# The tail of a one-core decoder step: GpSimd makes the first gate unit's low half, three tiles of the last expert's rows are placed and added while the pair rows load, and the ends of the rows come in another order

## The chip, the cores and the metric

One core of one Trainium2 chip runs the whole program. The metric is the device time of one execution in microseconds (us). The kernel before takes 607.81 us, the median of three runs (607.52 to 608.54).

The engines are written as the profile writes them: PE is TensorE, DVE is VectorE, ACT is ScalarE, POOL is GpSimd, SP is the engine that issues most DMAs. PEld is a weight load of PE.

## The reference, cut to what matters

One layer over 576 tokens (512 of a prompt, 64 of eight samples) of 1024 channels, all in float32:

```python
h = x + mixers(rms_norm(x)) @ w_out
# hierarchical MoE: top group of 4, then top 2 of its 4 experts; 16 experts of width 512
for e in range(16):
    y += combine[:, e:e+1] * ((silu(xf @ w_gate[e]) * (xf @ w_up[e])) @ w_down[e])
h = h + y
gate = sigmoid(rms_norm(h, norm_ple_g) @ w_ple_gate)
h = h + (p @ w_ple_proj) * gate
return rms_norm(h, norm_final_g)
```

The change lies behind the last expert: the sum of each token's two expert rows, the gate, and the last norm.

## The kernel before, in words

**Rows and tiles.** The tokens lie in five tiles of rows, t = 0 to 4; the first four have 128 rows and the last has 64. `H` holds the residual rows on chip.

**Weights.** They come in units of 1 MB (128 partitions by 2048 words) into six slots of `raw`. A float32 product is made of three passes, so each unit is cut in two: ACT copies it to a rounded `hi` (`split_high`), and another engine makes `lo = raw - hi` (`split_low`). `hi` and `lo` have three slots each. PE multiplies in threes: hi by hi, hi by lo, lo by hi (lines 2088 to 2090). Nearly all `lo` halves are made by DVE (line 1443); POOL makes seven (line 698), six early ones and the third gate unit's. The four units of the gate are `N_GATE` to `N_GATE + 3`.

**Experts.** Step by step an expert's rows are gathered, multiplied, and scattered by POOL with an indirect DMA to `pairs` in DRAM, two rows for each token (`scatter`, line 891). A second list of rows that would not fit an expert's 128 places ("spill") is worked on beside it and scattered with one more indirect DMA (line 922). The last expert's rows are not scattered. ACT and DVE cut its result from PSUM into `last_hi` and `last_lo`, and PE places them by a product with a one-hot matrix, `last_hot` (`last_product`, line 2646; DVE builds `last_hot` in `last_rows`, line 1857).

**Behind the experts.** When both scatters have landed, POOL sets `pairs_full` with a memset, and SP loads the pair rows, the first tile in two halves of columns and the others whole. For each tile DVE adds the placed rows of the last expert (`last_add`, line 1966) and then the two loaded pair rows, weighted (`combine`, lines 1974 and 1976; for tile 0 in halves, `head`, lines 2027 and 2029), multiplies with a gain (line 1986; 2032 for tile 0), and PE turns the rows (`gate_rows`, `head_rows`). ACT and DVE cut the turned rows in `hi` and `lo` (`normed_high`, `normed_low`), and PE multiplies with the gate's units (`gate_part`). While PE waits for the pair rows it runs products that nobody reads (`keep_clock`, line 2107).

**The end.** The gate's outputs come in eleven pieces (`GATE_OUT`). For each, ACT takes the sigmoid and DVE multiplies and adds (`gated`); ACT squares, POOL makes the root, and the two halves of a row tile are scaled: the left half by ACT (`left_norm`), the right one by DVE (`right_norm`). SP then stores the tile. The tiles end in the order of `FINISH`: 4, 0, 1, 2, 3.

**What sets the order.** Nothing is scheduled by a tool: each engine's work stands in the code in the order in which it runs, and semaphores tie the engines. `lo_dve` and `lo_pool` count the `lo` halves made by DVE and POOL, `hi_done` those by ACT; `last_ps` counts tiles that PE has placed, `res_act` and `res_dve` the copies out of PSUM, `lists_in` tells PE that `last_hot` is complete. PE's part between the last expert and the first gate product reads:

```python
last_product(0)
last_product(1)
keep_clock(bank[4], 18)
pe.wait_ge(head_norm, 1)
```

and DVE's part ahead of it:

```python
last_step(STEPS - 1)
last_members()
last_rows()
split_low(N_GATE)
split_low(N_GATE + 1)
for half in range(2):
    last_low(half)
```

## Time and profile before

| what | before |
|---|---|
| median of three runs | 607.81 us (607.52 to 608.54) |
| the profiled execution | 610.51 us |
| its span | 608.7 us |
| granted PE clock, mean | 0.983 |
| PE busy | 581.8 us (96%) |
| DVE busy | 499.9 us (82%) |
| ACT busy | 357.4 us (59%) |
| POOL busy | 198.9 us (33%) |
| chain that ended last | PE 79%, DVE 10%, DMA 3%, POOL 2%, ACT 2% |

The span is the time from the first to the last event that the profiler saw; 1.8 us of the profiled execution lie around it. Stretches are named by their place in the span: the last expert ends at about 527 us, the first gate product starts at 539.94 us, the last one ends at about 600 us, and the rest is the last norm and the stores. Busy shares are means over stages with different limits, so the stage from 515 us on is read by itself, by its order of time.

### The profile page before, as it was taken

How to read it: one execution, taken by the hardware profiler on the slowest of the kernel's cores; microseconds unless marked ns; L12 is line 12 of the kernel's file. 1: busy time of each engine (PE TensorE's matmuls, PEld its weight loads, DVE VectorE, ACT ScalarE, POOL GpSimd, SP SyncE). 2: the span in 40 equal slices, each digit the busy share in tenths (PEclk: the TensorE clock that was granted, in tenths of full speed). 3: DMA queues.
4: the chain of work that ended last, by engine and by line, in shares of the span. 5: the costliest groups of instructions: out<-in, count | busy, mean ns of one | idle time of the engine just before them, and what ended most of it. 6: DMA issues, size and time to landing. Idle time of an engine off the chain costs nothing.

```text
span 608.7 us, 9398 instructions
## 1 busy us (share of the span) xinstructions
PE 581.8 (96%) x3247; PEld 486.5 (80%) x3247; DVE 499.9 (82%) x561; ACT 357.4 (59%) x378; POOL 198.9 (33%) x224
## 2 busy tenths in 40 slices
PE   6799999999999899999999999999999999889994
PEld 4799987987887687788888888888888888677783
DVE  5678997998644766999999999999999986878576
ACT  6541444234635626787777778777877775623256
POOL 8154863997200010134213312312221311221123
PEclk9799999999999789999999999999999999999998
DMA  9979120206342527899999999999999986770004
GB/s 232 274 220 335 67 72 1 70 22 220 120 166 89 172 62 259 284 350 394 395 385 384 371 390 375 384 385 394 392 356 378 400 319 222 275 298 1 1 0 155
DMA packets 74919, 147.19 MB, mean 242 GB/s; under 512 B 10012, under 2 KB 21884, under 8 KB 74431
## 3 DMA queue, kind: packets, MB, share of 16 engines
q1 hardware_dynamic: 68133, 132.69, 61.4%
q0 software_dynamic: 5008, 9.55, 4.2%
q10 hardware_dynamic: 1746, 4.53, 2.2%
q8 instruction: 20, 0.33, 0.2%
q14 instruction: 12, 0.10, 0.0%
HBM read 140.70 MB, written 14.00 MB: 254 GB/s over the span
## 4 chain that ended last, share of the span: by engine, by line
PE 79%; DVE 10%; DMA 3%; POOL 2%; ACT 2%; issue 2%; SPq 0%; POOLq 0%; ACTq 0%; DVEq 0%
PE pair L2088 21%; PE pair L2090 20%; PE pair L2089 20%; PE pair L2164 7%; PE pair L2112 3%; DVE pair L1506 2%; DMA h<-in_x_sample 2%; PE pair L2152 1%; PE pair L2097 1%; PE pair L2098 1%; PE pair L2481 1%; DMA raw<-pairs 1%; DMA pairs<-wide,conv 1%; DVE act L1436 1%; POOL lo L698 1%
## 5 line engine op out<-in xcount | busy, mean ns | idle before, releaser
L1443 DVE TENSOR_TENSOR lo<-raw,hi 128x2048 fp32r<-128x2048 f32 x104 | 235.6, 2290 | 44.6 <-ACT hi L997 43.7
L997 ACT ACTIVATE hi<-raw 128x2048 fp32r<-128x2048 f32 (+1 forms) x114 | 214.9, 1902 | 52.8 <-PE pair L2090 32.8
L2088 PE MATMUL pair<-hi,act 128*128 128x512 f32 (+1 forms) x580 | 232.6, 401 | 0.8 <-issue 0.5
L2090 PE MATMUL pair<-hi,act 128*128 128x512 f32 (+1 forms) x580 | 225.9, 390 | 0.0
L2089 PE MATMUL pair<-lo,act 128*128 128x512 f32 (+1 forms) x580 | 225.9, 389 | 0.0
L2088 PEld LDWEIGHTS pair<-hi,act 128*128 128x128 f32 (+1 forms) x580 | 109.3, 188 | 28.9 <-DVE lo L1443 3.4
L2090 PEld LDWEIGHTS pair<-hi,act 128*128 128x128 f32 (+1 forms) x580 | 109.1, 188 | 23.9
L2089 PEld LDWEIGHTS pair<-lo,act 128*128 128x128 f32 (+1 forms) x580 | 109.5, 189 | 20.9
L997 ACT ACTIVATE act<-pair 128x1024 fp32r<-128x1024 f32 (+3 forms) x50 | 37.8, 772 | 63.8 <-PE pair L2112 38.4
L891 POOL DMA_INDIRECT pairs<-two,few x15 | 38.5, 2565 | 104.7 <-DVE two L1800 97.3
L1506 DVE SCALAR_TENSOR_TENSOR pair<-conv,vecs,pair 128x512 f32<-128x512 f32 x104 | 69.5, 745 | 0.0
L2164 PE MATMUL pair<-act,hi 128*128 128x288 f32 x352 | 61.2, 296 | 0.0
L2164 PEld LDWEIGHTS pair<-act,hi 128*128 128x128 f32 x352 | 51.9, 189 | 0.1
L880 POOL COPY few<-vecs 128x1 uint32 (+1 forms) x15 | 9.0, 598 | 106.6 <-PE pair L2112 97.2
L698 POOL TENSOR_TENSOR lo<-raw,hi 128x2048 fp32r<-128x2048 f32 x7 | 32.3, 4612 | 20.3 <-ACT hi L997 20.3
L2164 PE MATMUL pair<-act,lo 128*128 128x288 f32 x176 | 37.7, 296 | 0.0
L2164 PEld LDWEIGHTS pair<-act,lo 128*128 128x128 f32 x176 | 28.4, 189 | 0.0
L2112 PE MATMUL pair<-ident,two 128*128 128x128 f32 (+1 forms) x200 | 25.4, 269 | 0.8 <-DVE two L1986 0.8
L740 POOL TENSOR_TENSOR two<-conv,vecs 128x992 f32<-128x992 f32 x8 | 17.3, 2192 | 26.4 <-DVE conv L1481 19.6
L2112 PEld LDWEIGHTS pair<-ident,two 128*128 128x128 f32 (+1 forms) x200 | 22.5, 141 | 4.2 <-issue 1.4
L1787 DVE TENSOR_TENSOR act<-pair,act 128x1024 fp32r<-128x1024 f32 x16 | 19.4, 1215 | 4.3 <-ACT act L997 4.3
L1010 ACT ACTIVATE work<-h 128x1024 f32<-128x1024 f32 (+1 forms) x10 | 10.6, 1056 | 20.9 <-DVE h L1610 10.2
(301 smaller groups left out, 594.6 us busy)
## 6 DMA issues: line engine op xcount, KB each, us to landing
raw<-in_w_exp_gate SPq DMA_DIRECT2D x32, 1024.0 KB, 11.4
raw<-in_w_exp_up SPq DMA_DIRECT2D x32, 1024.0 KB, 11.3
raw<-in_w_exp_down SPq DMA_DIRECT2D x32, 1024.0 KB, 12.5
h<-in_x_prompt SPq DMA_DIRECT2D x8, 512.0 KB, 7.1
raw<-in_w_in SPq DMA_DIRECT2D x8, 512.0 KB, 7.5
raw<-in_w_in SPq DMA_DIRECT2D x4, 1024.0 KB, 9.1
raw<-in_w_out SPq DMA_DIRECT2D x4, 1024.0 KB, 7.9
raw<-in_w_ple_gate SPq DMA_DIRECT2D x4, 1024.0 KB, 8.6
```

The costliest lines, as they stand in the source:

```text
L698: nc.gpsimd.tensor_tensor(lo[:, n % SPLIT, :], raw[:, n % RAW, :], hi[:, n % SPLIT, :].bitcast(F32), ALU.subtract).then_inc(lo_pool, 1)
L740: nc.gpsimd.tensor_tensor(sam_rows[q % 2].rearrange("p (s n k) -> p s n k", s=SEQS, n=DEC_SEQ), windows(b, i), vecs[:, b, 0:WIDTH].unsquee ...
L891: nc.gpsimd.indirect_dma_start(pairs, bass.IndirectOffsetOnAxis(sidx[:, :], 0), res, None, bounds_check=last_pair, oob_is_err=False).then_ ...
L997: return nc.scalar.activation(out_, in_, ACT.Copy)
L1443: nc.vector.tensor_tensor(lo[:, n % SPLIT, :], raw[:, n % RAW, :], hi[:, n % SPLIT, :].bitcast(F32), ALU.subtract).then_inc(lo_dve, 1)
L1506: nc.vector.scalar_tensor_tensor(out=to, in0=src, scalar=w, in1=conv_acc[k % 2], op0=ALU.mult, op1=ALU.add).then_inc(acc, 1)
L1787: nc.vector.tensor_tensor(xlo, pair[1][:, :].rearrange("p (c n) -> p c n", c=DC), xhi.bitcast(F32), ALU.subtract).then_inc(g_lo, 1)
L2088: mm(out_, x_hi, w_hi, start=start, stop=False)
L2089: mm(out_, x_hi, w_lo, start=False, stop=False)
L2090: return mm(out_, x_lo, w_hi, start=False, stop=stop)
L2112: ins = tr(to[:, c * P:c * P + r], src[0:r, c * P:(c + 1) * P], ident[0:r, 0:r])
L2164: ins = mm(outs[s], w[:, c, cols], x[:, c, s * HALF:(s + 1) * HALF], start=(c == 0 and w is w_hi and x is ahi), stop=(c == DC - 1 and last))
```

## The change

It does ten things, all from the last expert on. The names are those above.

1. The `lo` half of the first gate unit (`N_GATE`) is made by POOL behind its spill scatter, no longer by DVE. SP's load of the pair rows of tile 2 waits for POOL's count instead of DVE's.
2. `spill_res` is copied out of PSUM by ACT, ahead of ACT's `hi` half of `N_GATE`, no longer by DVE.
3. In the last step DVE copies the result of the step before (`result`) ahead of `hidden_low`, and makes the `lo` half of `N_GATE - 1` behind both.
4. SP itself waits for the scatters; POOL's memset between them goes (it stays for a branch that this input does not take).
5. PE places the last expert's rows of tile 2 ahead of the head, between 6 and 9 `keep_clock` products that were 18.
6. DVE adds the placed rows of tiles 0, 1 and 2 (`last_add`) one behind the other ahead of the head, and not ahead of each tile's own pair rows. They no longer wait for themselves; a new count, `row_add`, takes the place of `pair_add`.
7. `last_product(2)` leaves the place between the two halves of the first gate product.
8. ACT issues the load of the last norm's gain behind `normed_high(2)`, not ahead of the head.
9. At the end ACT takes the sigmoids of pieces 9 and 10 earlier, and DVE `gated(7)` to `gated(10)` earlier than the right halves.
10. The left half of the third tile to end is scaled by DVE (`left_scale`) and not by ACT.

```diff
+VECTOR_LEFT = 2
+LAST_ADD = [1, 2, 3, 7, 9]
+PAIR_ADD = [4, 5, 6, 8, 10]
...
             for n in range(N_GATE + 2, N_UNITS):
                 load_unit(n)
-            sp.wait_ge(pairs_full, 1)
+            sp.wait_ge(scattered, 16 * (STEPS - 1))
+            sp.wait_ge(spill_out, 32)
...
             for t in range(1, TILES):
-                if t >= 2:
-                    sp.wait_ge(*low_done(N_GATE + t - 2))
+                sp.wait_ge(*low_done(N_GATE + t - 2))
...
-                sp.wait_ge(y_left, i + 1)
+                sp.wait_ge(y_left, i + 1 if i < VECTOR_LEFT else i)
...
@@ gpsimd
-            g.wait_ge(spill_dve, SP_RES)
+            g.wait_ge(spill_act, SP_RES)
             nc.gpsimd.indirect_dma_start(pairs.rearrange("n (j d) -> (n j) d", j=LANES),
...
+            split_low(N_GATE)
...
-            g.wait_ge(scattered, 16 * (STEPS - 1))
-            g.wait_ge(spill_out, 32)
-            nc.gpsimd.memset(token[:, 1:2], 0.0).then_inc(pairs_full, 1)
+                nc.gpsimd.memset(token[:, 1:2], 0.0).then_inc(pairs_full, 1)
             split_low(N_GATE + 2)
@@ scalar
                 result(step_unit(e0, 5), e0 - 1)
+                act.wait_ge(spill_pe, SP_DOWN)
+                copy(spill_res, bank[2][:, 0:2 * P]).then_inc(spill_act, 1)
...
             normed_high(2, GATE)
+            load_final_gain()
             gate_sigmoid(1)
...
             gate_sigmoid(8)
             right_square(7)
+            gate_sigmoid(9)
             left_norm(1)
-            gate_sigmoid(9)
+            gate_sigmoid(10)
             right_square(8)
-            left_norm(2)
-            gate_sigmoid(10)
             right_square(9)
             right_square(10)
@@ vector
                 split_low(N_GATE - 2)
+                result(step_unit(e0, 5), e0 - 1)
+                hidden_low(e0)
                 split_low(N_GATE - 1)
-                hidden_low(e0)
-                result(step_unit(e0, 5), e0 - 1)
-                v.wait_ge(spill_pe, SP_DOWN)
-                nc.vector.tensor_copy(spill_res, bank[2][:, 0:2 * P]).then_inc(spill_dve, 1)
...
             last_rows()
-            split_low(N_GATE)
             split_low(N_GATE + 1)
...
             def combine(t):
-                last_add(t)
+                if t > 2:
+                    last_add(t)
                 v.wait_ge(pair_in[t], 16)
+                v.wait_ge(row_add, LAST_ADD[t])
...
+            def left_scale(i):
+                t = FINISH[i]
+                at = H[0:rows(t), t, 0:C]
+                v.wait_ge(norm_done, 3 * TILES + t + 1)
+                v.wait_ge(final_root, i + 1)
+                link(nc.vector.tensor_scalar(at, at, rs[0:rows(t), FINAL, t:t + 1], None, ALU.mult))
...
-            last_add(0)
+            for t in range(3):
+                last_add(t)
+            v.wait_ge(row_add, LAST_ADD[2])
             v.wait_ge(gain_in, 48)
...
             gated(6)
+            gated(7)
             right_norm(0)
-            gated(7)
+            gated(8)
             right_norm(1)
-            gated(8)
-            right_norm(2)
             gated(9)
             gated(10)
+            left_scale(VECTOR_LEFT)
+            right_norm(2)
             right_norm(3)
             right_norm(4)
@@ tensor
             last_product(0)
             last_product(1)
-            keep_clock(bank[4], 18)
+            keep_clock(bank[4], 6)
+            pe.wait_ge(row_add, LAST_ADD[0])
+            last_product(2)
+            keep_clock(bank[4], 9)
+            pe.wait_ge(row_add, LAST_ADD[2])
             pe.wait_ge(head_norm, 1)
...
             pe.wait_ge(xt_lo, TILES + 1)
-            last_product(2)
             gate_part(0, 1).then_inc(s_ps, 1)
+            pe.wait_ge(row_add, LAST_ADD[1])
             gate_rows(1)
```

The rows below show in what order the instructions of an engine stand in the built program; no time is in them.

First POOL, from the last step's scatter on, before; `pairs<-two,few` is that scatter, `pairs<-wide,conv` the spill scatter:

```order
L891 DMA pairs<-two,few 1152x1024 [waits res_act,res_dve,sidx_set,x_in0]
L922 DMA pairs<-wide,conv 4608x256 [waits spill_dve]
L933 TENSOR_LOAD conv [waits jobs_done]
L933 ISA x2
L934 COMPARE_AND_BRANCH
```

and now:

```order
L895 DMA pairs<-two,few 1152x1024 [waits res_act,res_dve,sidx_set,x_in0]
L926 DMA pairs<-wide,conv 4608x256 [waits spill_act]
L702 TENSOR_TENSOR lo<-raw,hi 128x2048 [waits pe_unit,hi_done]
L938 TENSOR_LOAD conv [waits jobs_done]
L938 ISA x2
L939 COMPARE_AND_BRANCH
```

The subtraction `lo<-raw,hi`, which is the first gate unit's low half, now stands directly behind the spill scatter, ahead of POOL's next read of the job count.

Next DVE behind the last step, before; `act<-place,conv` is `last_rows`, `lo<-raw,hi` a low half, and `act<-pair,act` the two `last_low`:

```order
L1851 TENSOR_TENSOR conv<-conv 128x5
L1857 TENSOR_SCALAR act<-place,conv 128x64 [waits dve]
L1857 TENSOR_SCALAR act<-place,conv 128x64 x8
L1443 TENSOR_TENSOR lo<-raw,hi 128x2048 [waits dve,pe_unit,hi_done]
L1443 TENSOR_TENSOR lo<-raw,hi 128x2048 [waits pe_unit,hi_done]
L1866 TENSOR_TENSOR act<-pair,act 128x4x128 [waits res_act] x2
```

and now:

```order
L1856 TENSOR_TENSOR conv<-conv 128x5
L1862 TENSOR_SCALAR act<-place,conv 128x64 [waits dve]
L1862 TENSOR_SCALAR act<-place,conv 128x64 x8
L1450 TENSOR_TENSOR lo<-raw,hi 128x2048 [waits dve,pe_unit,hi_done]
L1871 TENSOR_TENSOR act<-pair,act 128x4x128 [waits res_act] x2
```

One of the two low halves between `last_rows` and `last_low` is gone from DVE.

Last DVE around the head, before; `h<-pair,conv,h` is a `last_add`, `h<-raw,vecs,h` adds a pair row, and `act<-pair,act` are the low halves of the turned rows:

```order
L1966 SCALAR_TENSOR_TENSOR h<-pair,conv,h 128x1024 [waits last_ps]
L2027 SCALAR_TENSOR_TENSOR h<-raw,vecs,h 128x512 [waits head_in,gain_in,dve]
L2029 SCALAR_TENSOR_TENSOR h<-raw,vecs,h 128x512 [waits dve]
L2032 TENSOR_TENSOR two<-h,gain 128x512 [waits head_add]
L2027 SCALAR_TENSOR_TENSOR h<-raw,vecs,h 128x512 [waits pair_in0]
L2029 SCALAR_TENSOR_TENSOR h<-raw,vecs,h 128x512 [waits dve]
L2032 TENSOR_TENSOR two<-h,gain 128x512 [waits pair_add]
L2040 TENSOR_TENSOR act<-pair,act 128x4x128 [waits head_hi]
L2043 TENSOR_TENSOR act<-pair,act 128x4x128 [waits xt_hi]
L1966 SCALAR_TENSOR_TENSOR h<-pair,conv,h 128x1024 [waits last_ps]
L1974 SCALAR_TENSOR_TENSOR h<-raw,vecs,h 128x1024 [waits pair_in1,dve]
L1976 SCALAR_TENSOR_TENSOR h<-raw,vecs,h 128x1024 [waits dve]
```

and now:

```order
L1970 SCALAR_TENSOR_TENSOR h<-pair,conv,h 128x1024 [waits last_ps] x3
L2041 SCALAR_TENSOR_TENSOR h<-raw,vecs,h 128x512 [waits head_in,gain_in,row_add]
L2043 SCALAR_TENSOR_TENSOR h<-raw,vecs,h 128x512 [waits dve]
L2046 TENSOR_TENSOR two<-h,gain 128x512 [waits head_add]
L2041 SCALAR_TENSOR_TENSOR h<-raw,vecs,h 128x512 [waits pair_in0]
L2043 SCALAR_TENSOR_TENSOR h<-raw,vecs,h 128x512 [waits dve]
L2046 TENSOR_TENSOR two<-h,gain 128x512 [waits row_add]
L2056 TENSOR_TENSOR act<-pair,act 128x4x128 [waits head_hi]
L2059 TENSOR_TENSOR act<-pair,act 128x4x128 [waits xt_hi]
L1980 SCALAR_TENSOR_TENSOR h<-raw,vecs,h 128x1024 [waits row_add,pair_in1]
L1982 SCALAR_TENSOR_TENSOR h<-raw,vecs,h 128x1024 [waits dve]
```

Three `last_add` stand ahead of the first pair row where one stood, and the one ahead of tile 1's pair rows is gone (tile 2's too, further on).

## Rows read from the trace of the kernel before

**Rows 1.** Chain of waits, 515 to 609 us: start, us, what.
```profile
523.50 5.30 DMA pairs<-wide,conv
529.04 5.58 DMA raw<-pairs
```
**Rows 2.** Timeline of DVE: start, us, engine, line, operation, out<-in, count, idle before.
```profile
520.76 0.68 DVE L1800 COPY two<-pair 128x512 f32<-128x512 f32 x1
...
523.06 1.56 DVE L1857 TENSOR_SCALAR act<-place,conv 128x64 fp32r<-128x64 f32 x9
524.85 4.49 DVE L1443 TENSOR_TENSOR lo<-raw,hi 128x2048 fp32r<-128x2048 f32 x2 [0.23 <-PE pair L2090]
529.26 1.28 DVE L1866 TENSOR_TENSOR act<-pair,act 128x512 fp32r<-128x512 f32 x2
531.13 1.28 DVE L1966 SCALAR_TENSOR_TENSOR h<-pair,conv,h 128x1024 f32<-128x1024 f32 x1 [0.59 <-PE pair L2646]
534.75 0.76 DVE L2027 SCALAR_TENSOR_TENSOR h<-raw,vecs,h 128x512 f32<-128x512 f32 x1 [2.33 <-DMA raw<-pairs]
...
600.85 0.75 DVE L2019 SCALAR_TENSOR_TENSOR h<-h,rs,work 128x512 f32<-128x512 f32 x1 [0.44 <-POOL rs L966]
```
**Rows 3.** Timeline of ACT behind the last expert.
```profile
519.70 0.59 ACT L997 ACTIVATE two<-pair 128x512 f32<-128x512 f32 x1
...
527.39 1.08 ACT L997 ACTIVATE act<-pair 128x512 fp32r<-128x512 f32 x2 [0.75 <-PE pair L2090]
528.41 1.91 ACT L997 ACTIVATE hi<-raw 128x2048 fp32r<-128x2048 f32 x1
```
**Rows 4.** Timeline of PE, from the spill's last product to tile 1's gate.
```profile
519.19 1.93 PE L2539 MATMUL pair<-raw,wide 128*32 128x256 f32 x32
...
530.00 2.02 PE L2646 MATMUL pair<-act 128*128 128x512 f32 x6 [0.98 <-DVE act L1866]
531.86 4.18 PE L2107 MATMUL pair<-ident 128*128 128x128 f32 x36
...
539.94 0.47 PE L2088 MATMUL pair<-hi,act 128*128 128x512 f32 x1
...
542.77 1.07 PE L2646 MATMUL pair<-act 128*128 128x512 f32 x4
...
551.45 1.20 PE L2646 MATMUL pair<-act 128*128 128x512 f32 x4 [1.13 <-DVE act L1436]
```
**Rows 5.** Timeline of POOL behind the last expert.
```profile
522.23 0.97 POOL L891 DMA_INDIRECT pairs<-two,few  x1 [16.50 <-DVE two L1800]
523.50 0.99 POOL L922 DMA_INDIRECT pairs<-wide,conv  x1 [0.31 <-issue]
...
530.41 4.55 POOL L698 TENSOR_TENSOR lo<-raw,hi 128x2048 fp32r<-128x2048 f32 x1 [1.40 <-ACT hi L997]
```
**Rows 6.** Timelines of POOL and DVE, two places where both work on SBUF.
```profile
115.94 2.19 POOL L740 TENSOR_TENSOR two<-conv,vecs 128x992 f32<-128x992 f32 x1
116.00 2.15 DVE L1567 SCALAR_TENSOR_TENSOR shift<-mv,lr 128x5 f32<-128x5 f32 x1
...
302.08 2.29 DVE L1443 TENSOR_TENSOR lo<-raw,hi 128x2048 fp32r<-128x2048 f32 x1 [0.36 <-ACT hi L997]
302.50 2.75 POOL L891 DMA_INDIRECT pairs<-two,few  x1 [6.52 <-DVE two L1800]
```
**Rows 7.** Windows: length, busy by engine, granted PE clock, DMA share, GB/s.
```profile
17.00:18.00 1.00, 0.00 (x0) 0.00 (x0) 1.00 (x1) 1.00 (x3) 0.90 (x2) 1.00 0.97 243
18.00:19.00 1.00, 0.73 (x7) 0.76 (x8) 1.00 (x2) 0.93 (x2) 0.00 (x0) 0.66 1.18 305
...
25.00:26.00 1.00, 1.00 (x9) 1.00 (x9) 0.48 (x1) 0.49 (x1) 0.00 (x0) 0.93 0.93 280
```
**Rows 8.** Windows of the last stores, one tile and the last two.
```profile
600.50:602.00 1.50, 0.00 (x0) 0.00 (x0) 1.12 (x3) 1.50 (x4) 1.00 (x3) 1.00 0.86 350
605.00:608.00 3.00, 0.00 (x0) 0.00 (x0) 0.47 (x1) 0.50 (x1) 0.00 (x0) 0.57 0.87 350
```

More of the change, by code:

```diff
@@ L110 @@
 SP_LIST, SP_ROWS, SP_GATE, SP_UP, SP_INNER, SP_DOWN = range(1, 7)
-SP_ROWS_SB, SP_SILU, SP_INNER_SB = range(1, 4)
+SP_ROWS_SB, SP_SILU, SP_INNER_SB, SP_RES = range(1, 5)
 GENERAL = 6 + 1 + OVERFLOW_MAX + 6
-SP_PICKED, SP_LISTED, SP_MUL, SP_RES = range(TILES, TILES + 4)
+SP_PICKED, SP_LISTED, SP_MUL = range(TILES, TILES + 3)
 def expert_at(s):
@@ L1305, in _, with load_final_gain @@
             split_high(N_GATE + 2)
-            src = a["norm_final_g"].rearrange("(o d) -> o d", o=1)
-            act.dma_start(gain_final[:, :], src.to_broadcast([P, D])).then_inc(final_gain_in, 16)
+            def load_final_gain():
+                src = a["norm_final_g"].rearrange("(o d) -> o d", o=1)
+                act.dma_start(gain_final[:, :], src.to_broadcast([P, D])).then_inc(final_gain_in, 16)
             def gate_square(t):
@@ L1965, in last_add @@
                 v.wait_ge(last_ps, t + 1)
-                link(nc.vector.scalar_tensor_tensor(out=H[0:r, t, :], in0=pair[t % 2][0:r, :], scalar=last_w[0:r, t:t + 1],
-                                                    in1=H[0:r, t, :], op0=ALU.mult, op1=ALU.add))
+                nc.vector.scalar_tensor_tensor(out=H[0:r, t, :], in0=pair[t % 2][0:r, :], scalar=last_w[0:r, t:t + 1],
+                                               in1=H[0:r, t, :], op0=ALU.mult, op1=ALU.add).then_inc(row_add, 1)
             def combine(t):
                 r = rows(t)
-                last_add(t)
+                if t > 2:
+                    last_add(t)
                 v.wait_ge(pair_in[t], 16)
+                v.wait_ge(row_add, LAST_ADD[t])
                 link(nc.vector.scalar_tensor_tensor(out=H[0:r, t, :], in0=pair_rows[t][0:r, 0:D], scalar=w1[0:r, t:t + 1],
@@ L1976, in combine @@
                 nc.vector.scalar_tensor_tensor(out=H[0:r, t, :], in0=pair_rows[t][0:r, D:2 * D], scalar=w2[0:r, t:t + 1],
-                                               in1=H[0:r, t, :], op0=ALU.mult, op1=ALU.add).then_inc(pair_add, 1)
+                                               in1=H[0:r, t, :], op0=ALU.mult, op1=ALU.add).then_inc(row_add, 1)
             def gained(t):
@@ L2020, in right_norm, with head @@
                                                in1=gain_final[0:r, C:], op0=ALU.mult, op1=ALU.mult).then_inc(y_sb, 1)
-            def head(half_of, arrived, added, made):
+            def left_scale(i):
[4 more added lines that the diff above has]
+                link(nc.vector.tensor_scalar(at, at, rs[0:rows(t), FINAL, t:t + 1], None, ALU.mult))
+            def head(half_of, arrived, added, count, made):
                 row = two[:, half_of]
```

21 lines of the change are left out of this document (11 added, 10 removed).

## The prediction, made before the change was timed

> **What bounds the kernel now.** I read the page's shares first, then the chain of waits from the last expert on, then the engines' timelines for the same stretch, since shares over the whole span say nothing of a tail. The reader is to see four things.
>
> First, the scatters are on the path: the spill scatter is issued at 523.50 and lands 5.30 us later, the pair rows are then loaded from 529.04 and land 5.58 us later, at 534.62 [rows 1]. DVE had nothing to do for 2.33 us and starts the head at 534.75 [rows 2]. I call that start H; the first gate product follows 5.19 us behind it, at 539.94 [rows 4].
>
> Second, DVE comes late once more behind it. PE waits 1.13 us for a low half that DVE has just made, and places tile 3 at 551.45 [rows 4]. From there PE works nearly without a break to 600 us, so what is won or lost ahead of 551 us shifts all the rest by as much.
>
> Third, H hangs on the load alone: the last `last_low` ends at 530.54, which I call L, and the only `last_add` ahead of the head ends at 532.41 [rows 2], 2.2 us before the rows are there.
>
> Fourth, POOL and DVE get in each other's way where both read SBUF. A DVE operation on five words per partition, with two inputs in SBUF, starts 0.06 us behind a two-input operation of POOL (2.19 us), takes 2.15 us and ends when that one does [rows 6]. The other way round, a scatter issued 0.42 us behind the start of a DVE low half takes 2.75 us, ending 0.88 us behind that low half; the one issued beside small operations took 0.97 [rows 5, 6]. So each waits for the other's instruction to end.
>
> **The change part by part.** The sum is made against the profiled execution, 610.51 us with 1.8 us around its span of 608.7. It is 2.7 us above the median of the runs, 607.81; I add the difference to the median.
>
> *POOL's low half.* ACT's copy of the step's result ends at 519.70 + 0.59 = 520.29 [rows 3], and now comes after DVE's. The scatter started 0.79 us behind the last of these copies (520.76 + 0.68 to 522.23 [rows 2, 5]), so it is now issued at 521.1. But there DVE now makes the low half of the unit before, from about 520.5 (behind `hidden_low`, 0.7 us behind ACT's copy) for 2.29 us, to 522.8. By the 0.88 above, the scatter ends at 523.65, not at 523.20; the spill scatter follows 0.31 later and takes 0.99 [rows 5], and POOL starts its low half at about 524.95. It takes 4.55 us [rows 5], to 529.5.
>
> DVE meanwhile does the small operations that lay between 521.44 and 524.62 [rows 2], less the copy that goes to ACT, from 522.8: `last_rows` runs from about 524.0 to 525.6. Its remaining low half cannot come before that, so POOL is first by 0.7 us or more. DVE's operation has two inputs in SBUF and so waits to 529.5. Up to three of the nine `last_rows` operations may be caught behind POOL too, 0.5 us more; I take them as caught. The low half then ends at 532.3 and the two `last_low` (1.28 in all, with a small overlap) at L = 533.4, instead of 530.54: **+2.9**. The work is taken from DVE, but DVE stands still for longer than it saves. Bounds: no waiting at all gives L = 529.7 (ACT's half is ready about 0.5 us sooner, as PE no longer waits for DVE's copy of 521.44 but for its own product ending at 519.19 + 1.93 [rows 2, 4]), which is −0.8; a second turn of POOL ahead of DVE's gives 4.5 us more (rival 2).
>
> The Trainium skill says of this in "SBUF — State Buffer", section "Who interferes with whom", that a DVE instruction with two SBUF inputs contends with a GpSimd instruction that reads SBUF, and that the second to issue is blocked to the end of the first; the rows show it with a short DVE operation, none shows a whole DVE low half behind a POOL one. By that rule L is 533.4, without it 529.7. The skill's "VectorE: DVE Perf Modes", section "Mode 2×_2P — use both read ports for one tensor", would put a float32 `tensor_scalar` from SBUF to SBUF on both ports as well; by it the rest of `last_rows` is caught, without it L is 0.5 us sooner. No row of before shows that by itself.
>
> *Three tiles placed ahead of the head.* PE began to spin 1.32 us behind L (531.86) and 36 records of 18 products took 4.18 us [rows 4], so six take 1.39. `last_product(2)` takes 1.07 [rows 4], so it ends at L + 3.8, and the third `last_add`, 1.28 [rows 2], at L + 5.1. The first two hide beside PE's spinning. H becomes L + 5.2 = 538.6. The pair rows come 0.4 later through the scatter and 0.2 sooner without POOL's memset between 528.80 and 529.04 [rows 1], at 534.8, and are hidden. H was L + 4.2, so this part costs **+1.0**; with the +2.9, H moves by **+3.9**.
>
> *What that buys.* Two `last_add` of 1.3 go from DVE between H and 551.45, 2.6 us, and `last_product(2)`, about 0.9, from PE. DVE was 1.13 late and gains 1.7 on PE, so it comes 0.6 early and PE no longer waits: 0.9 + 1.13 = **−2.0**. ACT's copy of the turned rows lies between and may take part of that lead back; if DVE stays the bound only 0.9 is won.
>
> *Small edits.* The spill copy on ACT costs it 0.4 us ahead of its half of the first gate unit, which POOL still has in time. The gain's load leaves the stretch in which the pair rows load; that could bring them sooner, but they are hidden now. Both 0.
>
> *The end.* DVE no longer makes a right half (0.75, behind a wait of 0.44 [rows 2]) ahead of the last two pieces, so these come about 1.1 us sooner, and the last roots with them. But that tile's store now leaves behind the last pieces, and the stores run one behind the other: one tile of 0.52 MB passes in the 1.5 us window and the last two in the 3 us one, both at 350 GB/s, 1.3 to 1.5 us each [rows 8]. Three in a row begin some 1.1 us sooner than two did and take 1.3 longer. The bounds are −1.0 (the store of the last tile finds the queue free) and +0.6; I take **−0.2**.
>
> *PE's clock.* PE is done with the last expert at about 527 and now has almost nothing until DVE is through, some 3 us, and then 1.4 us more ahead of L; it idled 0.98 there [rows 4]. Early in the span the clock fell from 2.4 to 1.2 GHz (1.00 to 0.50 granted; 0.66 is the mean of the window) right behind a window in which PE did nothing, and was back in the window 25 to 26 [rows 7]. Between L and H PE has 3.4 us of work (0.9, 1.39, 1.07): at half clock that is 3.4 us more, without a fall 0. The row is near enough to expect a fall, but over part of the work: **+1.2**.
>
> Sum: 3.9 − 2.0 − 0.2 + 1.2 = **+2.9**, a span of 611.6, and 607.81 + 2.9 = **610.7 us**. Its own range, with the clock between 0 and 3.4 and half a microsecond on the rest, is 609.0 to 613.4.
>
> **The rivals.**
>
> 1. *DVE is not shut out* (faster). If DVE's low half runs beside POOL's from 526.2, L is 529.7 and H = L + 5.2 = 534.95, +0.2 on before. Then 0.2 − 2.0 − 0.2 = −2.0: 605.8 us. It decides itself at one instruction, the DVE low half behind `last_rows`: 2.3 us from 526.2, or later. For it: no row shows these two operations side by side. Against it: both pairs of rows of the fourth point, in one of which it is this very kind of low half that keeps POOL out.
>
> 2. *POOL takes two turns* (slower). Its other low half, of the third gate unit, has ACT's half at 528.41 + 1.91 = 530.3 [rows 3], or half a microsecond sooner; DVE asks for the port between 529.5 and 530.0. If POOL is served first, DVE waits another 4.55 us: L = 537.9, H = 543.1, +8.4; −2.2 and the clock's 1.2 make +7.4: 615.2 us. For it: the two requests fall within half a microsecond. Against it: DVE has waited longer.
>
> 3. *The gain behind the head fails.* The port costs +3.9 as forecast, but ACT's copy keeps the low half late, PE waits on, and only 0.9 is won: 3.9 − 0.9 − 0.2 + 1.2 = +4.0, 611.8 us. For it: DVE's lead is only 0.6 us. Against it: ACT works little there.
>
> **How the numbers follow.** Forecast 0.55, rival 1 0.22, rival 2 0.15, rival 3 0.08. I predict the forecast's 610.7. From 605.4 to 613.8 the range takes in rival 1, the forecast's own range and rival 3, and leaves out rival 2 and the edges. A measurement of this kernel can tell 0.2%, 1.2 us, from no change. Faster than 606.6 is rival 1 but for its upper edge, 0.21. Within 0.2% ends the forecast without a fall of the clock, 0.14. Slower is the rest, 0.65.
>
> **What would show it.** In the profile of the changed kernel: POOL's low half starting near 525 us; DVE's low half behind `last_rows` (or a `last_rows` operation) taking well over 2.3 us or starting behind 529; the last `last_low` ending near 533.4; the head starting near 538.6 with no wait for a DMA; no wait of PE for tile 1's low half ahead of `last_product(3)`; a granted clock of 0.5 somewhere between 530 and 540; three stores close together at the end. A DVE low half of 2.3 us near 526 and a head near 535 would make the prediction wrong, and so would a head at 543.

## The result: slower by 1.6%, and the profile after

The changed kernel takes 619.89 us, the median of six runs (615.1 to 620.55); the kernel before, measured together with it, took 608.69 (607.52 to 612.13). The ratio is 1.0158, with a 95% interval of 1.0132 to 1.0184. The forecast was 610.7 in a range up to 613.8. The prediction was wrong: the sign was right, the size was not.

The profiled execution took 615.1 us, its span is 613.3. Its stretch ahead of the tail happened to be short: the spill's last product starts at 516.01 us, where before it starts at 519.19 [rows 4]. So all times below are also counted from that start ("+19.4" is 19.4 us behind it). By that count the tail takes 97.3 us instead of 89.5.

The timeline of POOL (start, us, engine, line, operation, out<-in, count, idle before) answers to [rows 5]:

```profile
517.96 2.43 POOL L895 DMA_INDIRECT pairs<-two,few  x1 [15.41 <-ACT two L1000]
520.69 0.97 POOL L926 DMA_INDIRECT pairs<-wide,conv  x1 [0.30 <-issue]
521.68 4.56 POOL L702 TENSOR_TENSOR lo<-raw,hi 128x2048 fp32r<-128x2048 f32 x1
526.66 4.49 POOL L702 TENSOR_TENSOR lo<-raw,hi 128x2048 fp32r<-128x2048 f32 x1 [0.41 <-ACT hi L1000]
```

The second low half starts 0.42 us behind the end of the first. It had waited 0.41 us for ACT's half. The timeline of DVE beside it, which answers to [rows 2]:

```profile
517.26 2.28 DVE L1450 TENSOR_TENSOR lo<-raw,hi 128x2048 fp32r<-128x2048 f32 x1
...
520.83 10.86 DVE L1862 TENSOR_SCALAR act<-place,conv 128x64 fp32r<-128x64 f32 x9
531.92 2.29 DVE L1450 TENSOR_TENSOR lo<-raw,hi 128x2048 fp32r<-128x2048 f32 x1 [0.23 <-DVE act L1862]
534.12 1.28 DVE L1871 TENSOR_TENSOR act<-pair,act 128x512 fp32r<-128x512 f32 x2
536.29 1.28 DVE L1970 SCALAR_TENSOR_TENSOR h<-pair,conv,h 128x1024 f32<-128x1024 f32 x1 [0.89 <-PE pair L2663]
538.00 1.28 DVE L1970 SCALAR_TENSOR_TENSOR h<-pair,conv,h 128x1024 f32<-128x1024 f32 x1 [0.42 <-PE pair L2663]
540.48 1.28 DVE L1970 SCALAR_TENSOR_TENSOR h<-pair,conv,h 128x1024 f32<-128x1024 f32 x1 [1.20 <-PE pair L2663]
541.80 0.75 DVE L2041 SCALAR_TENSOR_TENSOR h<-raw,vecs,h 128x512 f32<-128x512 f32 x1
```

The nine operations of `last_rows` take 10.86 us instead of 1.56 [rows 2]. They wait for no semaphore in between. The view of that one line gives the shortest, the median and the longest of the nine in ns; a window of 0.4 us shows where the longest starts:

```profile
L1862 DVE TENSOR_SCALAR act<-place,conv x9: 242/245/5302, 520.8 to 531.4; 128x64 fp32r<-128x64 f32 x9
```

```profile
521.00 5.30 DVE L1862 TENSOR_SCALAR act<-place,conv 128x64 fp32r<-128x64 f32 x1
```

It is the second of the nine. It ends at 526.30, 0.06 us behind POOL's first low half. Three short ones pass before POOL comes back. The sixth starts 0.05 us behind POOL's second low half and is caught to the end of that one:

```profile
526.71 4.49 DVE L1862 TENSOR_SCALAR act<-place,conv 128x64 fp32r<-128x64 f32 x1
```

Three more short ones follow, and only then comes DVE's own low half. L, the end of the last `last_low`, is 535.40 (+19.4; before +11.35), and the head starts at 541.80 (+25.8; before +15.6).

PE, which waits for the lists (answers to [rows 4]), and windows of it with its granted clock in the third column from the end:

```profile
516.01 1.93 PE L2556 MATMUL pair<-raw,wide 128*32 128x256 f32 x32
...
531.80 1.65 PE L2124 MATMUL pair<-ident 128*128 128x128 f32 x6 [8.19 <-DVEq L1865]
533.10 1.20 PE L2663 MATMUL pair<-act 128*128 128x512 f32 x2
534.86 3.10 PE L2663 MATMUL pair<-act 128*128 128x512 f32 x6 [0.56 <-DVE act L1871]
...
556.17 1.09 PE L2663 MATMUL pair<-act 128*128 128x512 f32 x4
```

```profile
526.00:528.00 2.00, 0.00 (x0) 0.00 (x0) 2.00 (x5) 1.97 (x3) 1.59 (x2) 1.00 0.39 65
528.00:530.00 2.00, 0.00 (x0) 0.00 (x0) 2.00 (x1) 0.10 (x1) 2.00 (x1) 0.51 0.84 286
...
536.00:538.00 2.00, 2.00 (x7) 1.56 (x6) 1.28 (x1) 0.00 (x0) 0.00 (x0) 0.50 0.94 356
538.00:540.00 2.00, 2.00 (x15) 1.91 (x15) 1.28 (x1) 0.00 (x0) 0.00 (x0) 0.93 1.16 324
```

PE idles for 8.19 us, the clock falls to 1.2 GHz (0.50), and the six products that took 2.02 us [rows 4] take 3.10. The last line is `last_product(3)`, ahead of which PE does not wait now.

### The profile page after: what moved, and what is told of

It is laid out like the page before. It is cut to its first block and busy times, and to the rows that moved or that the text cites. A ratio compares the mean times of both kernels' runs of the same rounds, so it can differ in the third digit from the quotient of the medians.

```text
span 613.3 us, 9388 instructions
## 1 busy us (share of the span) xinstructions
PE 579.3 (94%) x3241; PEld 484.0 (79%) x3241; DVE 507.7 (83%) x560; ACT 357.6 (58%) x378; POOL 210.1 (34%) x224
## 5 line engine op out<-in xcount | busy, mean ns | idle before, releaser
L884 POOL COPY few<-vecs 128x1 uint32 (+1 forms) x15 | 10.2, 677 | 104.8 <-PE pair L2129 95.7
L702 POOL TENSOR_TENSOR lo<-raw,hi 128x2048 fp32r<-128x2048 f32 x8 | 36.9, 4609 | 19.3 <-ACT hi L1000 19.3
L1013 ACT ACTIVATE work<-h 128x1024 f32<-128x1024 f32 (+1 forms) x10 | 10.6, 1056 | 20.2 <-DVE h L1617 10.2
L1794 DVE TENSOR_TENSOR act<-pair,act 128x1024 fp32r<-128x1024 f32 x16 | 19.4, 1215 | 2.7 <-ACT act L1000 2.7
```

The source lines that it names most:

```text
L702: nc.gpsimd.tensor_tensor(lo[:, n % SPLIT, :], raw[:, n % RAW, :], hi[:, n % SPLIT, :].bitcast(F32), ALU.subtract).then_inc(lo_pool, 1)
L1794: nc.vector.tensor_tensor(xlo, pair[1][:, :].rearrange("p (c n) -> p c n", c=DC), xhi.bitcast(F32), ALU.subtract).then_inc(g_lo, 1)
```

## The experiments

The theory: both low halves of POOL shut DVE out of `last_rows`, and the whole loss lies between the spill's product and L, but for what PE's clock adds behind it. The rivals: other parts of the change cost the time, or DVE waits for something else. This table gathers all runs. They were measured in several series; a ratio compares a kernel with the kernel before in the same series. L, the head's start and the end of the span are counted in the run's own profile from the start of the spill's last product.

| run | median, us (runs) | ratio to before, 95% | L | head | end |
|---|---|---|---|---|---|
| before | 608.7 to 610.0 | | 11.4 | 15.6 | 89.5 |
| changed | 619.89 (6) | 1.0158 (1.0132 to 1.0184) | 19.4 | 25.8 | 97.3 |
| changed_again | 617.44 (4) | 1.0132 (1.0093 to 1.0170) | 19.4 | 27.2 | 98.7 |
| changed_third | 617.50 (4) | 1.0135 (1.0103 to 1.0168) | 19.4 | 25.8 | 97.3 |
| low_on_dve | 611.15 (12) | 1.0013 (0.9990 to 1.0036) | 12.3 | 18.6 | 90.0 |
| pool_only | 612.04 (12) | 1.0034 (1.0016 to 1.0053) | 14.2 | 16.7 | 92.1 |
| one_turn | 612.64 (12) | 1.0055 (1.0037 to 1.0072) | 15.2 | 21.8 | 93.4 |
| order_back | 613.77 (12) | 1.0058 (1.0040 to 1.0076) | 13.9 | 20.9 | 93.5 |
| half_columns | 613.66 (1) | | 13.0 | 20.5 | 93.3 |
| rows_early | 613.41 (6) | 1.0063 (1.0043 to 1.0083) | 13.6 | 20.9 | 93.6 |
| clock_kept | 619.44 (5) | 1.0170 (1.0149 to 1.0192) | 19.5 | 28.1 | 100.8 |
| clock_kept_32 | 619.99 (6) | 1.0167 (1.0143 to 1.0191) | 19.5 | 25.8 | 97.3 |
| clock_kept_full | 616.74 (6) | 1.0120 (1.0100 to 1.0141) | 19.5 | 24.6 | 96.1 |
| two_tiles | 608.92 (12) | 0.9981 (0.9968 to 0.9994) | 11.2 | 15.1 | 88.3 |
| tiles_and_end | 607.43 (8) | 0.9952 (0.9934 to 0.9970) | 11.2 | 18.0 | 92.0 |
| tiles_and_end_2 | 609.05 (10) | 0.9984 (0.9967 to 1.0000) | 11.2 | 16.3 | 87.9 |
| tiles_end_clock | 608.30 (12) | 0.9967 (0.9952 to 0.9982) | 11.3 | 16.4 | 87.9 |
| end_alone | 609.36 (12) | 0.9992 (0.9978 to 1.0007) | 11.4 | 15.6 | 89.5 |

**Is it POOL's low halves?** `low_on_dve` gives the first one back to DVE:

```diff
-            split_low(N_GATE)          # POOL, behind the spill scatter
+            split_low(N_GATE)          # DVE, behind last_rows
```

> The change without its first part: the first gate unit's low half is made by VectorE again, directly ahead of the next one; everything else is as changed. Theory (the two POOL low halves shut VectorE out of its last_rows, and all that is lost is lost there): last_rows takes about 2.2 us again instead of 10.9, the last low half of the expert's result ends 11.4 us behind the start of the spill product, as in the kernel before, or up to 0.5 sooner, the head follows 5 us later, and with the 2.0 us won behind the head the time is 606 to 608.5 us. Rival (the third row placement ahead of the head, or the other small edits, cost the time): it stays at 613 us or more.

```profile
524.18 1.56 DVE L1861 TENSOR_SCALAR act<-place,conv 128x64 fp32r<-128x64 f32 x9
```

Measured: `last_rows` takes 1.56 us again, L comes at +12.3, and the ratio is 1.0013. In the same series the changed kernel took 617.44 (`changed_again`), so 6.3 us hang on that one low half. The time, 611.15, missed the 606 to 608.5 that was expected, and lies below the rival's 613: L is 0.95 later than before, and the head 6.3 behind L, not 5. The changed order of DVE is left in it (below).

`pool_only` is the kernel before with this low half on POOL, and SP's own waits:

```diff
-            sp.wait_ge(pairs_full, 1)
+            sp.wait_ge(scattered, 16 * (STEPS - 1))
+            sp.wait_ge(spill_out, 32)
...
+            split_low(N_GATE)          # POOL
...
-            split_low(N_GATE)          # DVE
```

> The kernel before with only the first gate unit's low half moved to POOL, and with SP waiting for the two scatters itself, so that POOL's queue does not hold the pair rows back. Theory: last_rows is caught behind both POOL low halves, the last low half of the result ends about 19 us behind the start of the spill product (8 later than before), the head 4.2 us behind that, nothing is won behind it, and PE runs for some microseconds at half clock: 616 to 620 us. Rival (what costs is the rest of the change): 607 to 611 us.

Both theory and rival missed. It loses only 2.1 us, and its profile shows why: `last_rows` is caught once, not twice. First DVE, then POOL:

```profile
520.99 6.59 DVE L1859 TENSOR_SCALAR act<-place,conv 128x64 fp32r<-128x64 f32 x9
527.80 2.29 DVE L1445 TENSOR_TENSOR lo<-raw,hi 128x2048 fp32r<-128x2048 f32 x1 [0.23 <-DVE act L1859]
```

```profile
522.43 4.59 POOL L700 TENSOR_TENSOR lo<-raw,hi 128x2048 fp32r<-128x2048 f32 x1
528.35 6.16 POOL L700 TENSOR_TENSOR lo<-raw,hi 128x2048 fp32r<-128x2048 f32 x1 [1.32 <-ACT hi L999]
```

Here ACT's half comes 1.3 us behind POOL's first instruction, DVE is through with `last_rows` by then and starts its low half 0.55 us ahead of POOL, and now it is POOL that waits: 6.16 us instead of 4.5. So the loss depends on two things: the gap between POOL's two low halves, and how much of `last_rows` is still to come when the first one ends. Here the sixth of the nine is caught and three are left; in the changed kernel it is the second, and seven are left.

**Is the second turn the larger part?** `one_turn` holds POOL's second low half:

```diff
+            g.wait_ge(*low_done(N_GATE + 1))
             split_low(N_GATE + 2)
```

> The changed kernel, with POOL's second low half (third gate unit) held until VectorE has made the low half of the second. Theory (a second POOL instruction that starts 0.4 us behind the first takes the other half of the loss): last_rows is caught once, for about 5.3 us, and ends near 11 us behind the start of the spill product, the expert's last low half some 14.3 us behind it (changed kernel: 19.4; before: 11.4), PE idles some 4 us, and the time falls to 611 to 614 us, as the prediction had it for one turn. Rival (VectorE is shut out by something other than POOL's port, or the second wait is hidden): within 0.4% of the changed kernel, 617 to 621.

```profile
522.02 6.62 DVE L1863 TENSOR_SCALAR act<-place,conv 128x64 fp32r<-128x64 f32 x9
```

L falls from +19.4 to +15.2, the ratio to 1.0055. One wait, and L comes 4.2 us sooner (4.8 between the medians of one series), though 0.9 later than expected. This is the case that the prediction had worked out at +2.9: it is +2.8 between the medians, +3.4 by the ratio and +3.9 in the profile.

**What brought the two low halves together?** `order_back` is the changed kernel with DVE's order at the last step as before (low half of `N_GATE - 1`, `hidden_low`, `result`):

```diff
                 split_low(N_GATE - 2)
-                result(step_unit(e0, 5), e0 - 1)
-                hidden_low(e0)
                 split_low(N_GATE - 1)
+                hidden_low(e0)
+                result(step_unit(e0, 5), e0 - 1)
```

> The changed kernel, both POOL low halves and all the rest, but VectorE's order at the last step as in the kernel before: low half of the unit ahead first, then hidden_low, then result. Theory (it is this order that brings POOL's two low halves close together: it holds the scatter behind a VectorE low half, 2.4 us instead of 1.0, and lets PE, and so ScalarE's third high half, be done 0.6 us sooner): as in pool_only, POOL's second low half starts about 1.3 us behind the first, VectorE is through with last_rows and has its own low half started by then, POOL waits for it and takes about 6.2 us; last_rows takes 6.6 us, not 10.9, and the time is that of pool_only less what tiles_and_end won, 608.5 to 611 us. Rival (the order does not matter, the second low half comes right behind the first): 615 to 619 us.

```profile
520.87 0.97 POOL L895 DMA_INDIRECT pairs<-two,few  x1 [16.50 <-DVE two L1807]
522.15 0.99 POOL L926 DMA_INDIRECT pairs<-wide,conv  x1 [0.30 <-issue]
523.16 4.59 POOL L702 TENSOR_TENSOR lo<-raw,hi 128x2048 fp32r<-128x2048 f32 x1
529.07 5.84 POOL L702 TENSOR_TENSOR lo<-raw,hi 128x2048 fp32r<-128x2048 f32 x1 [1.32 <-ACT hi L1000]
```

The mechanism is as expected: the scatter takes 0.97 again, the gap is 1.32, `last_rows` takes 6.59, POOL waits. The gap has two sides. POOL's first low half ends at +9.9 here and at +10.2 in the changed kernel; ACT's half for the second ends at +11.2 here and at +10.6 there. The lines of ACT, the changed kernel and then `order_back`:

```profile
524.67 1.91 ACT L1000 ACTIVATE hi<-raw 128x2048 fp32r<-128x2048 f32 x1
```

```profile
527.09 1.91 ACT L1000 ACTIVATE hi<-raw 128x2048 fp32r<-128x2048 f32 x1
```

With the old order DVE also gets further in `last_rows` before it is caught: its low half starts 0.45 us behind POOL's first one. So the second turn came from point 3 of the change, not from the low half alone. The time missed, 613.77 against 608.5 to 611: PE's clock fell in this profile too (`last_product(1)` takes 3.10 us), and the head is 7.0 behind L.

**Does DVE wait for POOL's instruction to end?** `half_columns` lets POOL make half of the columns in its first low half; the other half is not made:

```diff
-            split_low(N_GATE)
+            nc.gpsimd.tensor_tensor(lo[:, N_GATE % SPLIT, 0:D], raw[:, N_GATE % RAW, 0:D],
+                                    hi[:, N_GATE % SPLIT, 0:D].bitcast(F32), ALU.subtract).then_inc(lo_pool, 1)
```

> The changed kernel with POOL's first low half cut to half of its columns (1024 of 2048 elements a partition; the rest is not made, so the first gate unit's low half is partly old data). Theory (a last_rows operation on VectorE waits for the end of POOL's instruction, whatever that is): POOL's instruction takes about 2.3 us instead of 4.6, and the first caught last_rows operation about 3.0 instead of 5.3, ending within 0.1 us of POOL's. POOL's second low half is then ready 2.7 us after the first ends, which leaves VectorE time to be through with last_rows (1.3 us) and to start its own low half first, so that POOL is the one that waits. Rival (VectorE waits for something else that happens at that time, a semaphore or the scatter's data): the caught operation stays at 5.3 us.

```profile
524.28 2.41 POOL L931 TENSOR_TENSOR lo<-raw,hi 128x1024 fp32r<-128x1024 f32 x1
```

```profile
L1865 DVE TENSOR_SCALAR act<-place,conv x9: 241/241/3166, 523.4 to 527.6; 128x64 fp32r<-128x64 f32 x9
```

POOL's instruction is 2.15 us shorter, the caught operation 2.14. As expected: what DVE waits for is the end of POOL's instruction. (The kernel leaves half of a low half out, and was run once; its time says little.)

**Would DVE's own low half be caught as well?** `rows_early` moves `last_members` and `last_rows` ahead of an earlier low half, where DVE has time:

```diff
+                last_members()
+                last_rows()
                 split_low(N_GATE - 2)
...
             last_step(STEPS - 1)
-            last_members()
-            last_rows()
             split_low(N_GATE + 1)
```

> The changed kernel with last_members and last_rows moved ahead of the low half two units back, where VectorE waits for ScalarE, so that no last_rows operation is there to be caught; both low halves stay on POOL. Theory A (an operation that waits gets the port when POOL's instruction ends): VectorE's own low half (second gate unit), ready some 7 us behind the start of the spill product, waits for the end of POOL's first one at 10.2, runs ahead of POOL's second, and the last low half of the result ends near 13.8 us behind the start of the spill product (changed kernel 19.4, before 11.4): 1.001 to 1.005 of the kernel before. Theory B (a two-input low half is not shut out by POOL, only last_rows is): it takes 2.3 us from 7, and the last low half ends near 10.9: 0.994 to 0.999. Rival (POOL's second instruction goes first): the last low half ends near 18.3, 1.010 to 1.013.

DVE, then POOL:

```profile
526.60 5.49 DVE L1450 TENSOR_TENSOR lo<-raw,hi 128x2048 fp32r<-128x2048 f32 x1 [3.40 <-ACT hi L1000]
```

```profile
525.35 4.58 POOL L702 TENSOR_TENSOR lo<-raw,hi 128x2048 fp32r<-128x2048 f32 x1
530.33 6.18 POOL L702 TENSOR_TENSOR lo<-raw,hi 128x2048 fp32r<-128x2048 f32 x1 [0.40 <-ACT hi L1000]
```

Theory A holds: the two-input low half is caught too, to 2.16 us behind the end of POOL's first, and goes ahead of POOL's second though that one comes only 0.40 us later, which then waits in its turn. The time, 1.0063, is 0.8 us above the upper end; the clock fell again (last_product(1) 3.10 us).

**What does the clock cost?** `clock_kept`, `clock_kept_32` and `clock_kept_full` fill PE's waits in the changed kernel with products that nobody reads; the last of them reads:

```diff
+            keep_clock(bank[4], 35)            # 64 and 32 in the other two, with no more lines
             pe.wait_ge(lists_in, 3)
...
+                    if t == 0 and part is last_lo:
+                        keep_clock(bank[4], 7)
...
-            keep_clock(bank[4], 9)
+            keep_clock(bank[4], 16)
...
-            keep_clock(bank[4], 3)
+            keep_clock(bank[4], 6)
```

> The changed kernel with 64 more small products of the identity (0.116 us each at 2.4 GHz, about 7.4 us) on PE ahead of its wait for the lists, where it idles 8.2 us. Nothing else is changed. Theory (of the loss some 1.5 to 3 us is PE at half clock between the end of last_rows and the head): the granted clock stays at 1.00, last_product(1) takes 2.0 us instead of 3.1, VectorE's wait for the third placed tile shrinks from 1.2 to 2.6 to below 0.5, and the time is 1.5 to 3 us below the changed kernel's: 615 to 617.5. Rival (the clock costs nothing, as PE is ahead of VectorE): unchanged within 1 us, 617.4 to 620.

> The changed kernel with 32 more small products on PE ahead of its wait for the lists. In clock_kept 64 were too many: each is two matmuls in the trace, they took 14.5 us instead of the 7.4 meant, and PE itself came late (its last spin ended at 539.25). 32 take 7.3 us and fill PE's 8.2 us of idling. Theory (some 1.5 to 3 us of the loss is PE at half clock): granted clock 1.00 to the head, last_product(1) 2.0 us instead of 3.1, the head 5.2 us behind the last low half of the result instead of 6.4 to 7.8, time 1.005 to 1.011 of the kernel before (changed kernel: 1.0132 and 1.0158). Rival (the clock costs nothing): 1.013 or more.

> The changed kernel with small products in all of PE's waits from the last expert to the head: 35 ahead of the lists, 7 between the halves of the first placed tile, 7 more ahead of the head, 3 more between the head's halves. (In clock_kept_32 PE still waited 1.1 and 1.7 us around the lists, and last_product(1) ran at half clock, 3.10 us.) Theory (half clock costs 1.3 to 2.7 us between the last low half of the result and the head): granted clock 1.00 to the head, the head 5.1 us behind the last low half (changed: 6.4 and 7.8), the time 1.3 to 2.7 us below that of the changed kernel in the same call. Rival (what the clock costs there is hidden or given back): the same within 0.6 us.

The first went past its aim (134 matmuls from 524.37 on in 15.12 us, PE itself late, the head at +28.1) and the second short of it: with waits of 1.12 and 1.66 us left, the products took 3.10 us as in the changed kernel. Neither settles what was asked. The third kept the clock at 2.4 GHz:

```profile
534.54 2.04 PE L2665 MATMUL pair<-act 128*128 128x512 f32 x6
```

The head is then 5.13 us behind L, instead of 6.4 in two profiles of the changed kernel and 7.8 in the third, which is 1.3 or 2.7 us for the clock. In the profiles it arrives at the end: 96.1 us for the tail, against 97.3 and 98.7. The medians differ by 0.8 us (616.74 against 617.50 for `changed_third`), between the rival's 0.6 and the theory's 1.3; with intervals of 1.2 us and more to either side the medians do not show that anything is won.

**What is the rest of the change worth?** `tiles_and_end` keeps the third placed tile, the three `last_add`, the spill copy on ACT, SP's waits, the later load of the gain and the end, but neither POOL's low half nor DVE's new order (the edits of `low_on_dve` and `order_back` together); `two_tiles` is the same with two tiles ahead of the head and the third placed behind the first gate product, as before (cut):

```diff
-LAST_ADD = [1, 2, 3, 7, 9]
-PAIR_ADD = [4, 5, 6, 8, 10]
+LAST_ADD = [1, 2, 5, 7, 9]
+PAIR_ADD = [3, 4, 6, 8, 10]
...
-            for t in range(3):
+            for t in range(2):
                 last_add(t)
...
```

And `end_alone` is the kernel before with the end's order; `tiles_end_clock` is `tiles_and_end` with 4, 7 and 3 more small products in the three places where `clock_kept_full` has 7, 7 and 3.

> Both low halves on VectorE, and VectorE's order at the last step as before (low half of the unit ahead, hidden_low, result); left of the change are the three tiles placed ahead of the head, the spill copy on ScalarE, SP's own waits and the order at the end. Theory (the new order of result and hidden_low makes VectorE 1.3 us later, and three tiles ahead of the head cost 1.0 at full clock or 2.1 at half, for 2.4 won behind it): the last low half of the result ends about 11 us behind the start of the spill product (before 11.4), the head starts 16.2 to 17.3 us behind it (before 15.6), and the time is 0.8 to 1.9 us below that of the kernel before. Rival (what is won behind the head is not won where POOL's low half is gone): equal to the kernel before or up to 2 us above it.

> tiles_and_end once more (both low halves on VectorE in its old order; three tiles ahead of the head and the new end kept), since its one profile was its slowest run. Theory: 0.994 to 0.997 of the kernel before, and in the profile, if the clock holds, the head 16.4 us behind the start of the spill product, as in tiles_end_clock. Rival (the 2.6 us were the luck of few runs): 0.998 or more.

> As tiles_and_end, but only two tiles placed and added ahead of the head, the third behind the first gate product as in the kernel before. Theory: the second last_add is hidden behind the wait for the pair rows (2.2 us), so the head starts no later than before (15.6 us behind the start of the spill product), one last_add of 1.3 us goes from VectorE between the head and tile 3, PE's wait of 1.13 us there goes, and the time is 0.8 to 1.5 us below that of the kernel before. Rival (PE then waits elsewhere, or the head is late by PE's clock): within 0.5 us of the kernel before.

> The kernel before with only the other order at the end: the third tile's left half scaled by VectorE behind the last pieces, each gated piece one place sooner, ScalarE's sigmoids ahead. Theory: 0.2 us sooner, between 1.0 sooner and 0.6 later (three stores close together at the end), so 0.998 to 1.001 of the kernel before. Rival (most of the 2.6 us that tiles_and_end won is won here): 0.994 to 0.997.

> tiles_and_end with 14 more small products on PE where it waits: 4 between the halves of the first placed tile, 7 ahead of the head, 3 between the head's two halves. Theory (the spread of tiles_and_end, 605.6 to 612.7 us, is PE at half clock in some runs, around the last low half and around the head): the spread narrows to 605 to 608.5 us, with the granted clock at 1.00 from the spill product on. Rival (more products make PE late): the median goes above that of tiles_and_end, 607.4.

`tiles_and_end` is faster than the changed kernel, and its median lies 2.6 us below before in one series and 1.0 in another. The repeat, 0.9984 with an interval that touches 1, falls on the rival's side of what was expected: part of the 2.6 was probably the luck of few runs. Its head came at +16.3 as the theory had it. The clock tells its two profiles apart. In the first (612.7 us, the highest of its eight) it fell around last_product(1), which took 2.95 us, and again between 540 and 548 us (0.50 granted from 542 to 546); in the second it held, and last_product(1) took 2.03. The window that follows PE's wait for `last_low`, first profile, then second:

```profile
530.00:532.00 2.00, 1.90 (x6) 1.43 (x6) 1.26 (x2) 1.49 (x3) 1.91 (x1) 0.59 0.81 227
```

```profile
530.00:532.00 2.00, 1.76 (x7) 1.24 (x8) 1.41 (x3) 1.97 (x3) 1.35 (x1) 1.00 0.54 127
```

`tiles_end_clock` narrowed the spread of the runs (605.9 to 609.6 against 605.6 to 612.7) and did not lower the median. `two_tiles` won 1.1 us, inside what was expected. `end_alone` cannot be told from no change, as its theory had it.

**Why do the runs of the changed kernel differ by 5 us?** It was run again twice, with no edit.

> The changed kernel as it is, for a second profile. Its first profile was 615.1 us, the other five runs 619.3 to 620.6. Theory (the first profile's extra speed lies ahead of the tail, where PE's granted clock came out higher): the spill product starts near 519 us instead of 516, and from there to the end it takes the same 97.3 us within half a microsecond. Rival (the tail takes one of two courses): the spill product near 516 us, the tail 4 to 5 us longer, with VectorE caught once more or PE at half clock for longer.

> The changed kernel as it is, in the same call, to compare clock_kept_full with. All theories: 1.013 to 1.017 of the kernel before.

In `changed_third` the spill's product starts at 519.15, within 0.04 us of before, and the tail takes the same 97.3 us as in the first profile; its span is 616.4. So what made the first profile's 613.3 shorter lies ahead of the tail. `changed_again` met neither theory nor rival: its product starts at 517.12, between the two, and its tail is 98.7, 1.4 longer, with PE at half clock for longer. A late start with the long tail would be 619.7 us with the 1.8 around the span, which is where most of the first series' runs lie; none of those has a profile, so this is argued, not shown.

## Why the prediction was wrong, step by step

The sum in the first profile: L +8.0, the head behind L +2.2 (6.4 instead of 4.2), the stretch from the head to `last_product(3)` -2.3 (541.80 to 556.17, against 534.75 to 551.45 [rows 2, 4]), from there to the end -0.1 (57.1 against 57.25): +7.8. The prediction had +2.9, +2.2 (1.0 for the third tile and 1.2 for the clock), -2.0 and -0.2. One term is wrong, by 5.1 us. The 7.8 fits the medians of two later series (7.6 and 7.5 us above before); in the first the difference is 11.2, and what lies beyond the 7.8 there has no profile that shows it.

- **POOL's low half and the scatter ahead of it: right.** It starts at +5.7 (worked out: +5.8); the scatter behind DVE's low half takes 2.43 us (2.55); `last_rows` starts at +4.8, as worked out.
- **L, the failed step.** "I take them as caught", up to three operations of `last_rows`, and one wait of DVE's low half for one instruction of POOL. Two things were different. First, the operation that is caught is the second of nine and starts 0.68 us ahead of POOL's recorded start, so that seven of the nine come behind POOL, not up to three: `one_turn`, with one wait, has L at +15.2, not +14.25, so 0.9 us of the miss. (That its median meets the forecast's +2.9 is in part luck.) Second, POOL took a second turn, 4.2 us more. That was rival 2, with a chance of 0.15 because "DVE has waited longer". But the one that had waited was a short operation of `last_rows`; it passed, and DVE's low half was not yet asked for when POOL came back 0.42 us later. `rows_early` shows the other case: where the low half itself waits, it does go first. The question to ask was not who waits longer, but what stands between DVE's caught operation and its next long one: some 1.4 us of short ones (in `half_columns`, where the second is caught too, POOL ends at 526.69 and DVE's low half starts at 528.12), against a gap of 0.4.
- **The price of rival 2** was 615.2, from L at +18.7; L came at +19.4.
- **Three tiles ahead of the head: right.** L + 5.2 was worked out; 5.1 is measured wherever the clock holds (`tiles_and_end_2`, `tiles_end_clock`, `clock_kept_full`).
- **The clock, +1.2: right in two of three profiles** (1.3; 2.7 in the third); the medians do not show it. It fell behind an idling of 8 us, not of 3, but the longer one was not needed: in `one_turn` PE waits 3.95 us for the lists, and the six products take 3.10 as well.
- **What that buys, -2.0: right** (-2.3); PE does not wait ahead of `last_product(3)`, and rival 3 falls.
- **The end, -0.2: right** (-0.1): DVE's last operation ends 0.7 us sooner from `last_product(3)` on, but the span ends 3.8 us behind it instead of 3.2. The four prompt stores are issued within 5.0 us instead of 6.0, closer together, as the prediction had it; that they are what gives the time back is not shown by itself.
- **Small edits at nothing: not contradicted** for the spill copy and the gain's load: `tiles_and_end` has both and is no slower than before; neither was tried alone. DVE's new order stands in the sum as a `last_rows` that starts 0.9 later, and costs about that (L +12.3 in `low_on_dve`, +11.2 in `tiles_and_end_2`); that it would also move POOL's two low halves together was seen only as "half a microsecond sooner" for ACT's half, and not followed to its end.

The Trainium skill's rule in "SBUF — State Buffer", section "Who interferes with whom", that the second to issue is blocked to the end of the first, agrees with `rows_early` and `pool_only` in both directions (5.49 and 6.16 us). By the recorded starts it does not fit the caught operation of `last_rows`, which starts 0.68 us ahead of POOL's low half and is blocked all the same. The rule of the Trainium skill in "VectorE: DVE Perf Modes", section "Mode 2×_2P — use both read ports for one tensor", which the prediction gave 0.5 us, fits the runs: a float32 `tensor_scalar` is caught, and takes 5.30.

## What to carry to other kernels

Before work goes to POOL beside DVE, list every DVE operation that will start while it runs, the short ones with one input too, and count how much of DVE's queue must pass before its next long operation is asked for: if POOL's next instruction is ready sooner than that, DVE loses two instructions and not one. A change that makes a third engine finish earlier (here ACT's half, 0.6 us through DVE's new order) can close such a gap, and one wait on POOL opens it again. A bundle of ten edits is worth taking apart: with eight of them the median lies 1.0 or 2.6 us below before, and the other two cost 8.5 (609.05 against 617.50 us in one series).

## What the runs showed of the hardware that was not expected

For the first point, the nine operations of `last_rows` in the kernel before, beside the scatter alone; the shortest, the median and the longest in ns:

```profile
L1857 DVE TENSOR_SCALAR act<-place,conv x9: 246/248/469, 523.1 to 524.4; 128x64 fp32r<-128x64 f32 x9
```

- The caught operation lasts 0.69 to 0.76 us longer than POOL's instruction in each of five profiles (5.30 against 4.56, 5.31 against 4.57, 5.28 against 4.59 twice, 3.17 against 2.41): it starts ahead of POOL's recorded start, while POOL's scatter still runs. The scatter alone holds an operation too, but only to its own end: in `low_on_dve` one of the nine takes 0.37 us instead of 0.25, and in the kernel before the longest takes 0.47. Ahead of POOL's second low half in the changed kernel, which follows no scatter, an operation that starts 0.1 us sooner passes in 0.25 us. So the early hold is seen only where the low half stands right behind a scatter; why is open.
- A wait of 0.87 us on PE with the same work on both sides was followed by a granted clock of 0.59 in one profile of this kernel (`tiles_and_end`) and by 1.00 in the other. One profile says little of the median there.
